# Three modulation groups computed in the attention stage, and x tiles 4 to 9 fetched in two later steps

### What does this kernel compute?

```python
mod = silu(c) @ w_ada + b_ada          # shift1, scale1, gate1, shift2, scale2, gate2
h   = rmsnorm(x) * (1 + scale1) + shift1
q, k, v, glu_in, gate_in = split(h @ w_in)
A = sliding_window_attention(q, k, v)
B = conv_module(glu_in)                # GLU, depthwise conv of width 31, layernorm, swish, projection
m = (sigmoid(g_a) * (A @ w_attn_out) + sigmoid(g_b) * B) @ w_out
x = x + gate1 * m
x = x + gate2 * swiglu(rmsnorm(x) * (1 + scale2) + shift2)
y = rmsnorm_final(x)
```

### What was edited?

Six modulation groups had stood in the gated stage. Now three of them (ada6, ada7, ada8) are loaded behind glu1, glu2 and glu3, and computed among the pieces of the attention stage; ada4, ada5 and ada9 stay behind ga0, ga1 and ga2. SyncE issues x tiles 4 to 6 once ada3 has landed, and x tiles 7 to 9 and the constants once q1 has landed.

```diff
 # weight_order
-            part += [f"glu{i}" for i in range(4)]
+            for i in range(4):
+                part += [f"glu{i}"] + self.mods_below(s, i)
             for i, name in enumerate(GATED):
-                part += [name] + ([f"ada{4 + i}"] if s == 0 and i < 6 else [])
+                part += [name] + self.mods_gated(s, i)
...
+    def mods_below(self, s, i):
+        return [f"ada{5 + i}"] if s == 0 and i >= 1 else []
+    def mods_gated(self, s, i):
+        return [f"ada{(4, 5, 9)[i]}"] if s == 0 and i < 3 else []
...
 # pieces_between
         for c in range(8):
+            if s == 0 and c in (4, 6):
+                order += [(("mod", 3, c // 2 - 2), 640)]
             if c == 7:
                 order += y(5)
...
                 order += y(c - 2)
+        if s == 0:
+            order += [(("mod", 4, 0), 640)]
         order += [(("z", 7, 0), 512)] + y(6)
...
 # pe_piece (dve_piece calls dve_mod in the same way)
-        if kind in ("g", "a"):
+        if kind == "mod":
+            self.pe_mod(c, i, b)
+        elif kind in ("g", "a"):
...
 # gated_sequence
-        extra = [("row", 0, 0), ("row", 0, 1), ("mod", 3, 0), ("mod", 3, 1), ("mod", 4, 0), ("mod", 4, 1)]
+        extra = [("row", 0, 0), ("row", 0, 1), ("mod", 4, 1)]
...
 # gated_loads
-        self.load_after(s, GATED[i])
-        if s == 0 and i < 6:
-            self.load_after(0, f"ada{4 + i}")
+        for name in [GATED[i]] + self.mods_gated(s, i):
+            self.load_after(s, name)
...
 # pool_attention_and_conv
                 if kind == "a" and c % 2 == 1 and i == 2:
                     used.append(f"glu{c // 2}")
+                elif kind == "mod":
+                    used.append(f"ada{2 * c + i}")
...
 # sp_x_tiles
             if s == 0:
+                for tile, name in ((4, "ada3"), (7, "q1")):
+                    if t == tile:
+                        n = self.w_index[(0, name)]
+                        sp.wait_ge(self.sig(f"w_landed{n % 3}"), n)
                 self.fetch(self.xs0[t], rows, f"x_landed{t}", (s, t))
                 continue
```

More of the change, by code:

```diff
@@ L1412, in dve_piece @@
         done = self.sig("dve_glu")
-        if kind == "y" and i == 2 and c + 2 < 8:
+        if kind == "mod":
+            self.dve_mod(c, i)
+        elif kind == "y" and i == 2 and c + 2 < 8:
             self.dve_taps(s, c + 2)
```

### What did one profiled run look like?

One profiled execution on the slowest core, in us unless ns is written; L12 is line 12 of the kernel. 1 busy time (PEld: TensorE's weight loads), 2 busy tenths in 40 slices (PEclk: granted clock), 3 DMA queues, 4 the chain that ended last, 5 costly groups with the idle time before them and its releaser, 6 DMA issues.

```text
span 1346.3 us, 27585 instructions; the slowest of 8 cores (1340.7 to 1346.3 us)
## 1 busy us (share of the span) xinstructions
PE 1278.5 (95%) x9704; PEld 721.7 (54%) x9704; DVE 594.5 (44%) x1621; ACT 535.3 (40%) x1441; POOL 318.6 (24%) x435
## 2 busy tenths in 40 slices
PE   1699999999999999999999999999999999999997
PEld 1365555555664565565445655555655456666443
DVE  0355666476226422223373466665822632222125
ACT  1455777455215511113262377754621641111013
POOL 1103444310336100001221154441023610000121
PEclk9899999999999999999999999999999999999999
DMA  9917554589651533864537354547433163344223
GB/s 166 212 43 149 117 104 94 100 204 158 123 98 33 94 63 67 153 148 107 129 118 153 79 123 96 110 101 208 79 64 64 33 124 66 74 79 85 47 59 126
DMA packets 36549, 143.09 MB, mean 106 GB/s; under 512 B 7417, under 2 KB 9465, under 8 KB 26805
## 3 DMA queue, kind: packets, MB, share of 16 engines
q0 software_dynamic: 12576, 83.65, 35.6%
q1 hardware_dynamic: 23837, 57.67, 14.9%
HBM read 193.56 MB, written 11.40 MB: 152 GB/s over the span
## 4 chain that ended last, share of the span: by engine, by line
PE 82%; DMA 5%; DVE 4%; ACT 3%; issue 3%; POOL 2%; SPq 1%; DVEq 0%; ACTq 0%; POOLq 0%
PE psum_all L809 24%; PE psum_all L756 16%; PE psum_all L827 11%; PE psum_all L648 9%; PE psum_all L509 5%; DMA wsl<-wg 5%; PE psum_all L667 5%; PE psum_all L594 3%; PE psum_all L778 2%; DVE hT L1258 2%; PE psum_all L610 2%; PE psum_all L579 1%; ACT arena L867 1%; PE psum_all L516 1%; POOL arena L1809 1%
## 5 line engine op out<-in xcount | busy, mean ns | idle before, releaser
L809 PE MATMUL psum_all<-hT,wsl 128*128 128x384 bf16 x2112 | 345.4, 326 | 2.8 <-ACT hT L877 1.2
L809 PEld LDWEIGHTS psum_all<-hT,wsl 128*128 128x128 bf16 x2112 | 205.8, 98 | 140.5 <-issue 5.7
L1600 DVE TENSOR_TENSOR arena<-psum_all,arena 128x384 bf16<-128x384 f32 x132 | 73.4, 558 | 256.7 <-PE psum_all L809 245.6
L827 PE MATMUL psum_all<-wsl,arena 128*128 128x512 bf16 x792 | 172.9, 379 | 0.0
L1113 ACT ACTIVATE arena<-psum_all 128x384 bf16<-128x384 f32 x132 | 64.5, 494 | 259.3 <-PE psum_all L809 256.0
L1756 POOL TENSOR_TENSOR arena<-arena 128x384 bf16<-128x384 f32 (+2 forms) x152 | 123.1, 831 | 140.0 <-DVE arena L1377 140.0
L958 ACT ACTIVATE arena<-arena 128x193 f32<-128x193 f32 x288 | 127.6, 445 | 71.8 <-DVE arena L1370 71.7
L318 POOL DMA_DIRECT2D wsl<-wg x68 | 38.2, 563 | 488.4 <-PE psum_all L809 238.6
L756 PE MATMUL psum_all<-hT,wsl 128*128 128x384 bf16 x768 | 141.0, 327 | 4.8 <-ACT arena L1046 2.2
L648 PE MATMUL psum_all<-hT,wsl 128*128 128x416 bf16 (+2 forms) x768 | 142.7, 331 | 0.0
L756 PE MATMUL psum_all<-arena,wsl 128*128 128x384 bf16 x768 | 141.8, 327 | 0.0
(11 more groups left out here) (133 smaller groups left out, 1320.3 us busy)
## 6 DMA issues: line engine op xcount, KB each, us to landing
wsl<-wg POOLq DMA_DIRECT2D x67, 1024.0 KB, 10.3
arena<-xp SPq DMA_DIRECT2D x34, 512.0 KB, 10.7
wsl<-wd POOLq DMA_DIRECT2D x8, 1408.0 KB, 10.7
yp<-arena SPq DMA_DIRECT2D x16, 512.0 KB, 2.7
arena<-arena SPq DMA_DIRECT2D x64, 78.2 KB, 2.4
arena<-arena SPq DMA_DIRECT2D x64, 78.2 KB, 2.3
arena<-arena SPq DMA_DIRECT2D x64, 78.1 KB, 2.4
arena<-arena SPq DMA_DIRECT2D x64, 78.1 KB, 3.5
```

The costliest lines, as they stand in the source:

```text
L809: m = nc.tensor.matmul(ps[:, 0:384], lhsT=v[:, kc, c0:c0 + 128], rhs=self.hT[:, kc, n0:n1], start=(kc == 0), stop=(kc == 7))
L827: m = nc.tensor.matmul(bank[t][:, :], lhsT=self.actT[:, 11 * kh + kc, 128 * t:128 * t + 128], rhs=v[:, kc, :], start=(kh == 0 and kc == 0) ...
L1600: i = nc.vector.tensor_tensor(out=self.actT[:, 2 * gi + fc, n0:n1], in0=self.bank(key)[:, 0:384], in1=self.sgs[turn % 2], op=ALU.mult)
```

### How fast was the old version?

| what | before |
|---|---|
| time, median of 3 | 1346.76 us (1345.37 to 1452.92) |
| profiled execution, own time | 1347.85 us |
| its span, slowest core | 1346.3 us |
| PE busy | 1278.5 us (95%) |
| PE waits for weights (wsl<-wg) in all | 32.5 us = 26.3 + 4.2 + 2.0 |
| DMA on the chain that ended last | 5% |

### What was expected?

The prediction took the DMA engines to bound the prologue and PE the attention stage (busy 92.49 of 93 us). 1346.1 less 1.5 less 0.3 was given as about 1344.5 us, range 1340.5 to 1348.

### Did it help?

The edit hardly moved the run time (+0.40%).

| what | before | after |
|---|---|---|
| time, median of 6 | 1346.62 us | 1351.55 us |
| ratio of the times, 95% interval | | 1.0040, [1.0028, 1.0051] |
| profiled execution, own time | 1347.85 us | 1351.28 us |
| span of its slowest core | 1346.3 us | 1349.8 us |
| PE busy | 1278.5 us | 1277.8 us |

The kernel became 0.40% slower, about 5.4 us.

The account below looks back on a forecast made before the run.

Parts of the forecast that it names:

- the term for the moved groups: Attention stage: three groups of about 0.8 us each move in, the sum of PE work stays, filling gaps may save 0.5 us.
- the loads removed later end no wait: Gated stage: taking weight loads out of it ends no wait, so it saves nothing.
- The way to slower that was named: Attention stage: three more weight loads delay the convolution's shifted copies by 2 to 3 us each, giving about 1352 us.
- A wait that was to stay and went: Gated stage, before 320.81 us: the 2.0 us weight wait stays, as ga3 still follows a modulation group and equal loads.
- The fetch of the x tiles: Prologue, bound by DMA: holding x tiles 4 to 6 until ada3 has landed brings 1 to 2 us earlier.
- That the moved pieces push the convolution ahead of its copies: First-pass convolution: loads do not matter; with ada4's load cut both waits stay, time 1351 to 1352 us.
- That every moved group costs alike: Each group costs its share of 6.2 us: about 1349.5 us with ada6 and ada7 moved, 1348.3 with ada8 alone.

### Why was the prediction wrong?

The forecast was 1344.5 us, a little faster (its terms, 1346.1 less 1.5 less 0.3, add up to 1344.3); the kernel takes 1351.55 us, 5.4 us slower by the ratio of 1.0040.

- **The main cause.** The depthwise convolution of the first pass reads shifted copies of a channel block, which SyncE's queue makes. Two weight loads now run while the copies for the last convolution piece are in flight, where one ran before. glu3's use sets off the load of ada4 (250.5 us on core 3; before, glu2's use did, at 211.1 us), and ada8, now computed right behind glu3, sets off that of ga1 (251.4 us; before, glu3's use did, at 248.7 us). In the 22 us from 250 us on, the weights move 2.10 MB in place of 1.05 MB. The last copy is issued no later than before (262.0 us against 262.1), but PE waits 3.68 us for the copies in place of 0.56. With the load of ada4 alone cut to a sixteenth, and every instruction in its place, no core waited there, and the ratio fell from 1.0040 (interval 1.0028 to 1.0051) to 1.0004 (0.9993 to 1.0015): about 4.8 of the 5.4 us.
- **The step that failed** is the term for the moved groups: PE work only moves, a saving of 0.3 us, and "the loads removed later end no wait". PE work was indeed neutral (busy 1278.5 and 1277.8 us), but attention and gated stage of the first pass became 5.9 us longer together, on the mean of the cores. The forecast took the stretch as bound by PE from a window that ends at 200 us; the waits arose near 231 and 268 us. A load in this kernel is started by the use of the weight three places earlier, and the forecast counted the loads by stage and did not ask which load each new use sets off, and beside what. Delayed copies stood in it as a way to slower, and at nothing in the sum.
- **The way to slower that was named.** The forecast gave delayed shifted copies, 2 to 3 us at each of the three loads more in the attention stage, 1352 us. The mechanism is right; that the total is so near is partly luck. PE waited for copies at two places, not three: near 268 us 3.2 us on the mean of the cores, with 1.7 us of slower matmuls behind it that the forecast did not have, and near 231 us 1.4 us on the mean. The larger wait comes from a load that belongs to the gated stage, ada4's, which the change pushes back by 39 us to stand beside the next one.
- **The part that wasn't in the forecast: the clock.** After the 3.68 us of idle time PE ran at a granted clock of 0.84 on average from 272 to 280 us, so part of it at the level of 1.2 GHz; in the kernel before the clock was 1.00 there. The last convolution piece took 5.70 us and not 4.20. With ada4's load cut it took 4.20 us.
- **A wait that was to stay and went.** The forecast kept a 2.0 us wait for the weights of ga3, in the gated stage. On core 3 it was gone after the change, and with it about 1.7 us of slower matmuls behind it; on the mean of the cores the gated matmuls' waits for weights fell from 1.2 to 0.1 us. The loads are issued as far apart as before, so why it went is open.
- **The fetch of the x tiles** was forecast at 1 to 2 us. With it alone the kernel took 0.9993 of the time before, 0.9 us less, with an interval of 0.9983 to 1.0003: just under the forecast, and too small to be sure of.
- **Rivals.** That the moved pieces push the convolution ahead of its copies, whatever is loaded, falls with the cut load. That every moved group costs alike falls by the first pass: with ada6 and ada7 alone moved (and the x steps) the last convolution piece had no wait for copies, and attention and gated stage grew by 1.4 us together; with ada8 alone moved (no x steps) the wait was 4.29 us on core 3, and they grew by 4.8 us. The ratios, 1.0018 and 1.0084, do not decide it by themselves, for 1.7 and 4.6 us of them lie in the second pass.
- **Open.** The smaller wait near 231 us (2.15 us on core 3) is there on some cores when ada6 and ada7 are moved and on none when only ada8 is; with ada8's load cut besides ada4's it was still there on four cores. What makes the second pass longer in some arrangements was not tested.

### What carries over to other kernels?

Where loads are set off by the release of buffers, moving a small consumer moves other loads too: write down, for each new point of use, which load it starts, and what is in flight then on the same DMA engines. A load that is nowhere waited for can still cost, through a small transfer that is: look first for the small copies that an engine waits for. Read the window in which the change acts to its end, for a busy engine in the first part says nothing of the last. And a wait of a few microseconds on TensorE may be paid for twice, by the idle time and by the slower clock behind it.

### What was not expected of the hardware?

The clock fell behind an idle stretch of 3.68 us. Windows of core 3 after the change (us; busy time of PE, PEld, DVE, ACT, POOL; granted clock, DMA share, GB/s), the last two around the wait:

```profile
257.00:266.50 9.50, 9.26 (x57) 5.63 (x58) 2.90 (x6) 3.83 (x9) 0.75 (x1) 1.00 1.02 220
266.50:272.00 5.50, 1.82 (x17) 0.89 (x18) 0.55 (x1) 0.49 (x1) 0.00 (x0) 0.92 0.72 164
272.00:280.00 8.00, 7.49 (x127) 3.75 (x120) 1.11 (x3) 3.46 (x7) 0.81 (x1) 0.84 0.05 11
```

From 1.00 the clock falls around the wait and is 0.84 on average over the next 8 us. The piece lost 1.5 us (5.70 less 4.20) on top of the wait. The length of the wait alone does not settle this: with the three groups moved and no x steps, the same piece took 5.67 us behind a wait of 2.58 us on core 1, and 4.20 us behind one of 2.63 us on core 4. The second surprise is the second pass: with ada8 alone moved it grew by about 4.6 us, from 543.5 to 548.0 us, though none of its work or loads was touched.
